# A transformer layer with retrieved experts on one core: 512 by 512 weight tiles, expert rows placed anew, loads a stage ahead

## What was changed

Weight tiles become 512 rows by 512 columns (also 1 MB): four of them make four output blocks, which accumulate side by side in four banks of PSUM; in a merge, four tiles of the gate and two of the branch. The second operand of a rotation or norm is finished four blocks at a time. The picks taken per place change, and the stages on cached keys and values, which took none, now take some. Gains of all norms are loaded once at the start; the decays of retention, the gate weights, the inputs for the residual and the row of the last norm's gain are loaded during the stage before; the last norm reads the sum from SBUF where it read it back from memory.

```diff
+    def get(self, sp, unit, w, k0, col):
+
+        self.free(sp, unit)
+        sp.dma_start(self.slot(unit), w[k0 * P:(k0 + 4) * P, col:col + 4 * P].rearrange("(k p) n -> p k n", p=P)
+                     ).then_inc(self.loaded[unit % SLOTS_W], 16)
...
 def stage_project(...)
...
-        sp.dma_start(n.W.slot(base + j), w[:, col0 + block_of * P:col0 + (block_of + 1) * P].rearrange("(k p) n -> p k n", p=P)
-                     ).then_inc(n.W.loaded[(base + j) % SLOTS_W], 16)
+    def load(sp, u):
+        n.W.get(sp, base + u, w, u % 4 * 4, col0 + u // 4 * 4 * P)
...
-            def product(j):
-                n.W.ready(pe, base + j)
-                if j >= 2:
-                    pe.wait_ge(copied, j - 1)
-                for k in range(KD):
-                    last = nc.tensor.matmul(ps[:, j % 2, 0:C], n.W.slot(base + j)[:, k, :], src[:, k, 0:C],
-                                            start=(k == 0), stop=(k == KD - 1))
+            def product(i, kq):
+                n.W.ready(pe, base + 4 * i + kq)
+                for b in range(4):
+                    if kq == 0 and i:
+                        pe.wait_ge(copied, 4 * i - 3 + b)
+                    for k in range(4):
+                        last = nc.tensor.matmul(ps[:, b, 0:C], n.W.slot(base + 4 * i + kq)[:, k, b * P:(b + 1) * P],
+                                                src[:, 4 * kq + k, 0:C], start=(kq == 0 and k == 0), stop=(kq == 3 and k == 3))
...
+            for i in range(quads + 1):
+                before = in_quad[i - 1] if i else []
+                for kq in range(4):
+                    if i < quads:
+                        G.bg(pace[kq])
+                    if norm and kq < len(before):
+                        scale(before[kq])
...
 def stage_merge
...
+            for i in range(QUADS):
+                G.bg(pace[0])
+                for b in range(4):
+                    j = 4 * i + b
+                    dve.wait_ge(gated, j + 1)
...
+                    if b < 3:
+                        G.bg(pace[1])
...
 def stage_cached_scores, stage_cached_values
...
         @block.vector
         def _(dve):
+            G.bg(pace)
...
 def stage_compress
...
+                G.bg(pace)
...
-            G.bg(pace)
+            G.bg(4 * pace)
...
 def front
...
+            def load_ahead(sp):
+                load_inputs(sp, n, tiles, x)
+                sp.dma_start(grow[:, :], i["norm_ffn"][0].rearrange("(o d) -> o d", o=1).to_broadcast([P, D])).then_inc(n.row_loaded, 16)
...
-        kept = [(n.x1_dram[G.c0 + col:G.c0 + col + rows, :], rows, col) for _s, rows, col in tiles]
...
-        stage_norm(nc, tag("nf"), G, kept, i["norm_ffn"][0], hT, n.ident, keep=rows2, pace=pace["norm"])
+        stage_norm(nc, tag("nf"), G, tiles, n, n.g["norm_ffn"], hT, keep=rows2, held=x, grow=grow, pace=pace["norm"])
...
-        pace = dict(norm=6, project=5, merge=4, small=1, attend=1, compress=4)
+        pace = dict(norm=6, project=(2, 2, 2, 1), merge=(5, 2), small=1, retention=2, states=4, attend=2, compress=1, cached=(16, 13, 8, 5),
+                    memory=(22, 20))
...
-            n.W = WeightRing(es.enter_context(sbuf(nc, "W", [P, SLOTS_W, KD, P], high=True)),
+            n.W = WeightRing(es.enter_context(sbuf(nc, "W", [P, SLOTS_W, 4, 4 * P], high=True)),
```

More of the change, by code:

```diff
@@ L208, in __init__ @@
     def __init__(self, nc, start, end):
-        self.nc, self.holes = nc, [(start, end)]
+        self.nc, self.holes, self.held = nc, [(start, end)], {}
     def take(self, size, high):
@@ L312, in _ @@
             sp.wait_ge(n.s_base, 32)
+        @block.scalar
+        def _(act):
+            for column, gain, per in n.gain_columns:
+                act.dma_start(n.gains[:, column:column + per], gain.rearrange("(k p) -> p k", p=P), allow_slow_non_contiguous=True
+                              ).then_inc(n.gains_loaded, 16)
         @block.vector
@@ L334, in stage_norm, with _ @@
         block = es.enter_context(stage_block(nc))
[L336 to L345, removed]
+        slots = xt.shape[1]
+        gcol = n.gains[:, gain:gain + KD]
+        if held is None:
+            @block.sync
+            def _(sp):
+                for i, (src, rows, _c) in enumerate(tiles):
+                    if i >= 2:
+                        sp.wait_ge(turned, i - 1)
+                    sp.dma_start(xt[0:rows, i % 2, :], src).then_inc(loaded[i % 2], 16)
         @block.scalar
@@ L484, in swap @@
                 last.then_inc(swapped, 1)
[L486 to L495, removed]
+            for i in range(quads + 1):
+                before = in_quad[i - 1] if i else []
+                for kq in range(4):
+                    if i < quads:
+                        product(i, kq)
+                    if norm and kq < len(before):
+                        total(before[kq])
+                    at = kq - 1 if norm else kq
+                    if rope and 0 <= at < len(before):
+                        swap(before[at])
@@ L497, in _ @@
         @block.scalar
         def _(act):
[L499 to L514, removed]
-                last.then_inc(rooted, 1)
-            for i in range(len(order) + 1):
-                f = done[i - 1] if finish and norm and i and order[i - 1][1] is not None else None
-                if f is not None:
-                    square(i - 1, f)
-                if i <= last_pair:
-                    copy(2 * i)
-                if f is not None:
-                    root(f)
-                if i <= last_pair:
-                    copy(2 * i + 1)
+            for i in range(quads):
+                for b in range(4):
+                    if b < 3:
+                        act.wait_ge(product_done, 3 * i + b + 1)
+                    else:
+                        act.wait_ge(n.W.used, base + 4 * i + 4)
+                    nc.scalar.copy(home(4 * i + b), ps[:, b, 0:C]).then_inc(copied, 1)
+                for f in in_quad[i] if norm else ():
+                    act.wait_ge(copied, end_of(f))
+                    if f >= 2:
+                        act.wait_ge(normed, f - 1)
+                    for e in range(2):
+                        last = nc.scalar.activation(sq[:, f % 2, e, :], home(pairs[f][0] + e), ACT.Square)
+                    last.then_inc(squared, 1)
+                for f in in_quad[i] if norm else ():
+                    act.wait_ge(totalled, f + 1)
+                    for e in range(used):
+                        last = nc.scalar.activation(sq[:, f % 2, e, :], psf[:, f % 2, e, 0:C], ACT.Sqrt, scale=1.0 / width,
+                                                    bias=n_eps(nc)[:, :])
+                    last.then_inc(rooted, 1)
@@ L552, in _, with scale @@
-            if finish:
-                dve.wait_ge(const_loaded, consts)
-                if finish.first_scale:
-                    k = 2 if kind == "norm" else 1
-                    nc.vector.tensor_scalar(gn[:, 0:k], gn[:, 0:k], finish.first_scale, None, ALU.mult)
-                    dve.drain()
-            for i in range(len(order) + 1):
-                if finish and i and order[i - 1][1] is not None:
-                    finish_pair(i - 1, done[i - 1])
-                if i <= last_pair:
-                    G.bg(pace)
+            def scale(f):
+                b, g = pairs[f]
+                dve.wait_ge(rooted, f + 1)
+                nc.vector.reciprocal(ro[:, f % 2, 0:used, :], sq[:, f % 2, 0:used, :])
+                dve.drain()
+                for e in range(2):
+                    column = g + e if kind == "norm" else g
+                    last = nc.vector.scalar_tensor_tensor(home(b + e), home(b + e), n.gains[:, column:column + 1],
+                                                          ro[:, f % 2, e % used, :], ALU.mult, ALU.mult)
+                last.then_inc(normed, 1)
+                dve.drain()
@@ new lines, in turn @@
+            def turn(f):
+                b = pairs[f][0]
+                if f == 0:
+                    dve.wait_ge(table_loaded, 48)
+                dve.wait_ge(swapped, f + 1)
+                for e in range(2):
+                    nc.vector.tensor_tensor(ro[:, f % 2, e, :], psf[:, f % 2, e, 0:C], tab[:, P + C:P + 2 * C], ALU.mult)
+                    nc.vector.tensor_tensor(home(b + e), home(b + e), tab[:, P:P + C], ALU.mult)
+                dve.drain()
+                for e in range(2):
+                    last = nc.vector.tensor_tensor(home(b + e), home(b + e), ro[:, f % 2, e, :], ALU.add)
+                last.then_inc(turned, 1)
+                dve.drain()
@@ new lines, in _ @@
+            if norm:
+                dve.wait_ge(n.gains_loaded, n.gains_count)
+            if norm and finish.first_scale and G.index == 0:
+                g = n.gains[:, pairs[0][1]:pairs[0][1] + (2 if kind == "norm" else 1)]
+                nc.vector.tensor_scalar(g, g, finish.first_scale, None, ALU.mult)
+                dve.drain()
+            for i in range(quads + 1):
```

(101 more changed lines are left out.)

261 lines of the change are left out of this document (110 added, 151 removed).

## The computation

```python
h = rms_norm(x, norm_attn)
z = h @ w_in                      # 2048 x 12824: retention, sparse attention, memory queries, gates
branches = stack([retention(...), sparse_attention(...), memory_attention(...)])   # 3 x 1024 wide
up   = einsum('btcw,cwd->btcd', branches, w_branch)
gate = sigmoid(mg.reshape(B, T, 3, 2048))
x = x + einsum('btcd,btcd->btd', gate, up) @ w_out
q = rms_norm(x, norm_ffn) @ peer_wq            # 8 heads, 16 picks each: 128 picks a token
u = peer_u[eid]                                # rows of 2048
act = gelu(einsum('nd,nhkd->nhk', h, u))
x = x + einsum('nhk,nhkd->nd', gate * act, peer_v[eid])
```

## Baseline

| | before |
|---|---|
| median of 3 runs | 6088.28 us (6063.48 to 6117.97) |
| profiled execution's own time | 6071.37 us |
| span | 6069.5 us |
| TensorE busy | 3598.3 us (59%) |
| VectorE busy | 2975.1 us (49%) |
| GpSimd busy | 1921.8 us (32%) |
| moved by DMA | 1528.65 MB, 252 GB/s over the span |
| granted TensorE clock, mean | 0.759 of full speed |

### Its profile

One profiled execution on the slowest core, in us unless ns is written; L12 is line 12 of the kernel. 1 busy time (PEld: TensorE's weight loads), 2 busy tenths in 40 slices (PEclk: granted clock), 3 DMA queues, 4 the chain that ended last, 5 costly groups with the idle time before them and its releaser, 6 DMA issues. The chain is left out here.

```text
span 6069.5 us, 39443 instructions
## 1 busy us (share of the span) xinstructions
PE 3598.3 (59%) x14876; PEld 2850.0 (47%) x14876; DVE 2975.1 (49%) x3782; ACT 371.3 (6%) x906; POOL 1921.8 (32%) x1048
## 2 busy tenths in 40 slices
PE   8889979997165776845377567663540000065666
PEld 7778868786154555733266457553430000022222
DVE  1120330101765554833833461466359999955554
ACT  1000110100000000100110001000000000000000
POOL 0000000000055143421402340344225777756554
PEclk9989979998587787965667786786775555567888
DMA  5535515455299699975735895689756988989998
GB/s 143 145 104 133 142 50 153 128 156 153 73 335 345 205 323 319 327 257 172 276 112 198 292 337 184 235 305 372 237 192 278 379 362 357 371 345 401 411 408 360
DMA packets 891103, 1528.65 MB, mean 252 GB/s; under 512 B 48331, under 2 KB 748075, under 8 KB 753715
## 3 DMA queue, kind: packets, MB, share of 16 engines
q0 software_dynamic: 150336, 1094.78, 44.9%
q1 hardware_dynamic: 710626, 414.58, 24.8%
q10 hardware_dynamic: 29952, 16.78, 0.9%
HBM read 1506.98 MB, written 23.23 MB: 252 GB/s over the span
## 5 line engine op out<-in xcount | busy, mean ns | idle before, releaser
L2014 POOL DMA_INDIRECT ring<-in_peer_u,eid x256 | 481.9, 1882 | 2442.6 <-DVE gate L2104 1596.9
L1888 PE MATMUL m_psg<-hT,W 128*128 128x256 f32 (+1 forms) x3072 | 731.3, 399 | 280.9 <-DMA W<-in_w_in 262.2
L2014 POOL DMA_INDIRECT ring<-in_peer_v,eid x256 | 481.7, 1882 | 1063.3 <-DVE hx L2026 1010.8
L1888 PEld LDWEIGHTS m_psg<-hT,W 128*128 128x128 f32 x3072 | 609.9, 199 | 389.8 <-DMA W<-in_w_in 268.4
L2014 POOL DMA_INDIRECT ring<-in_peer_u,ex_eid x256 | 533.7, 2085 | 307.4 <-DVE ex_gate L2104 121.7
L2026 DVE SCALAR_TENSOR_TENSOR hx<-ring,dots,hx 128x2048 f32<-128x2048 f32 x256 | 602.6, 2354 | 26.8 <-DMA ring<-in_peer_v,eid 11.1
L2021 DVE SCALAR_TENSOR_TENSOR ring<-ring,h 128x2048 f32<-128x2048 f32 x256 | 579.6, 2290 | 37.0 <-DMA ring<-in_peer_u,ex_eid 35.8
L2021 DVE SCALAR_TENSOR_TENSOR ring<-ring,hx 128x2048 f32<-128x2048 f32 x256 | 575.3, 2289 | 40.4 <-DMA ring<-in_peer_u,eid 24.9
L2272 PE MATMUL ex_ps<-ring,ex_wdiag 128*128 128x512 f32 x768 | 401.9, 687 | 265.7 <-DMA ring<-in_peer_v,ex_eid 265.7
L2026 DVE SCALAR_TENSOR_TENSOR ex_x<-ring,ex_dots,ex_x 128x2048 f32<-128x2048 f32 x160 | 376.3, 2352 | 260.1 <-DMA ring<-in_peer_v,ex_eid 244.3
L2014 POOL DMA_INDIRECT ring<-in_peer_v,ex_eid x256 | 399.6, 1561 | 291.4 <-PE ex_ps L2272 196.4
(11 more groups left out here) (481 smaller groups left out, 4353.9 us busy)
## 6 DMA issues: line engine op xcount, KB each, us to landing
W<-in_w_in SPq DMA_DIRECT2D x200, 1024.0 KB, 5.7
W<-in_w_branch SPq DMA_DIRECT2D x96, 512.0 KB, 4.0
W<-in_w_out SPq DMA_DIRECT2D x32, 1024.0 KB, 5.8
W<-in_w_mem_kv SPq DMA_DIRECT2D x16, 1024.0 KB, 5.9
W<-in_peer_wq SPq DMA_DIRECT2D x16, 1024.0 KB, 5.6
ms_keys<-in_cache_mem_k SPq DMA_DIRECT2D x8, 1024.0 KB, 5.0
mv_vals<-in_cache_mem_v SPq DMA_DIRECT2D x8, 1024.0 KB, 5.0
na_x<-in_x_prompt SPq DMA_DIRECT2D x4, 1024.0 KB, 8.1
```

Source lines behind the costliest of these rows:

```text
L1888: last = nc.tensor.matmul(ps_g[:, s, 0:C], n.W.slot(base + 2 * j)[:, k, :], hT[:, k, 0:C], start=(k == 0), stop=(k == 15))
L2014: nc.gpsimd.indirect_dma_start(n.ring[:, pick.slot, :], None, table, bass.IndirectOffsetOnAxis(ids, 0)).then_inc(n.landed[pick.slot], 16)
```

## A guess before measuring

The prediction took the second group as bound by weights arriving late beside gathers of expert rows. Gains of 430, 90 and 40 us against minus 90 were put at net 470 to 540, say 510: 5575 us, range 5400 to 5780.

## Timing with the edit

Run time went down by 5.4%.

The kernel takes 5763.63 us (median of four runs, 5750.86 to 5768.55) where the kernel before took 6089.67 us beside it (also the median of four): a ratio of 0.9461, 95% interval 0.9415 to 0.9506, or 326 us less.

What follows compares the result with a forecast made beforehand.

Steps and rivals of the forecast that it cites:

- The weight stages: Second group's merges and projections: some 380 us and some 240 us over matrix time; 430 of these 620 us expected back.
- a small piece that takes its turn behind a large one: Second group: weights in 512 byte pieces arrive late beside gathers in 8 KB pieces; the change makes the pieces 2 KB.
- Rows moved into other stages: About 110 rows at some 2.4 us move into retention, attention and cached keys, partly fitting idle VectorE time: minus 90 us.
- some contention: Stages receiving moved rows: some contention for their cache loads, named beside the minus 90 us without its own size.
- Early loads: Tables and inputs loaded ahead take most of 83.9 us before the last norm's transposes; with smaller waits of both groups, 90 us.
- Rows left for the last stage: Last stage: rows of the first group no longer left for it, a gain of 40 us.
- The other side: Moved rows bind VectorE and transfers in their stages, merges bound by total bytes keep their length; kernel ends near 6160 us.

## Looking back

### Why the prediction was nearly right, and what was mis-sized

The kernel went from 6089.67 to 5763.63 us, 326 us less, where 5575 us (510 us less) was forecast with a range of 5400 to 5780 us. It lies 16 us inside that range, and partly by luck: the largest term against the change was much too small, and a gain that the sum did not have made up for part of it.

**The main cause.** The kernel is faster because weights now come in pieces of 2 KB instead of 512 bytes while the expert rows are gathered. With the same loads in number (four a tile) and the rows moved, it took 5951 us with small pieces and 5809 us with large ones, and 5764 us with one load a tile. With small pieces, four loads a tile and the rows where they had been it took 6088 us, as the kernel before beside it (6086 us). With large pieces, one load and the rows where they had been it took 5789 us. So the large pieces, with the early loads and the new order of blocks, hold all but about 25 us of the gain. If four loads a tile cost 45 us there too, which was not run, the pieces alone are worth some 254 us, an estimate (6088 less 5789, less 45). Moving the rows was worth 137 us beside small pieces and those 25 us beside large ones, where it gave 178 us in the stages that stream weights and 84.5 us in residual and norm and cost 233 us in the stages that received the rows.

**The weight stages (the prediction: 430 us back of 620 us over their matrix time).** Right in size: 449.5 us. 261 of them came without moving a row, 178 with the rows (both by cuts at the last matrix instruction, which give 439 in all). The mechanism, a small piece that takes its turn behind a large one, is borne out by the packet counts. In 20 us of a merge of the kernel before, the gathers' queue moved 1054 packets and the weights' queue 1073; in 70 us of a merge with 2 KB pieces, 3123 and 3120. One for one, weights get 27 GB/s in pieces of 512 bytes and 88 GB/s in pieces of 2 KB. The Trainium skill says in "DMA: Bandwidth & Descriptors", section "Queues, rings and completion order", that each engine takes turns between its queues a packet at a time. The traces agree in the counts; whether a turn is one piece or several, they do not tell. The third merge with 64 rows in it took 249 us, moving 90 MB at 362 GB/s, where with small pieces (four loads a tile) it took 302 us at 299 GB/s. Of these 54 us, 27 are time that weights hold the engines less (31.5% of 302.4 = 95 us against 27.6% of 248.7 = 69 us), 3 the same for the gathers, and the rest are gaps that closed. A second gain follows, a small one: TensorE's granted clock in the third merge rose from 0.79 to 0.93 of 2.4 GHz, the two levels mixed, and its busy time there fell from 186.8 to 181.9 us.

**Rows moved into other stages (the prediction: minus 90 us for 110 rows).** This is the step that failed. It was 162 rows by the trace's counts: 59 from the merges and 61 from the projections, but also 36 from residual and norm and 4 from the query projection (each count within a row), which the prediction did not move. The stages that received them grew by 258.7 us, 1.6 us a row. The prediction took VectorE's idle time as the measure of what fits. In attention on cached keys that measure did not fail for VectorE: without the rows' bytes, VectorE still doing its 99 us on them, the stage took 161.5 us, as long as before with no rows; with the bytes it took 217.4 us. The cost was the transfers, and the prediction had named them only as "some contention". In attention it was VectorE's own time (167.4 us with the bytes and 168.0 us without), in retention both. Not all of the 258.7 us is the rows: with the rows put back these stages fell by 233 us, and some 20 us of memory attention is TensorE's clock, 81.3 us at 0.50 for a part that took 59.5 us at 0.70. What set the clock there is open.

**Early loads (the prediction: 90 us).** Mis-sized: about 40 us in the two residual and norm stages, and perhaps 8 in retention (126.6 us before, 118.9 us with the rows put back). The 84 us before the last norm's transposes stood in a stage of 141.5 us in which VectorE spent 84.6 us on 36 rows of the first group. With loads early and the rows kept there it took 117.9 us, 24 us less; the first group's, which has no rows, went from 44.9 to 28.7 us. The other 84 us of that stage's 108 came from taking the rows out. The releaser that the profile names for the wait was true, but another chain of nearly the same length stood behind it.

**Rows left for the last stage (the prediction: 40 us).** There were none: the kernel before took its last four rows during the query projection. The last stage grew by 16 us, for which no cause was sought; in the six other kernels it took 1538 to 1550 us.

**The sum.** 430 + 90 + 40 - 90 is 470, and the prediction went on to 510 without a term for the other 40; measured, 326 between the medians and 303 between the profiled spans. The stages with moved rows took back some 170 us more than forecast, early loads and leftover rows gave 90 less, the last stage took 16, and the weight stages gave 20 more. The rows taken out of the residual stage gave 84 that the sum did not have.

**The other side (moved rows bind, merges bound by bytes keep their length, the kernel near 6160 us).** Its first half was true in size (258.7 us), its second was not: with all 64 rows in it the third merge took 249 us with large pieces and 302 us with small ones.

### What to carry to other kernels

Where small and large pieces share the DMA engines, widen the small ones first: in this kernel the same bytes landed sooner, and moving the large stream elsewhere then brought little. To see whether this is the limit, compare the packet counts of the two queues in a stretch where both have work. Before moving background work into an idle stage, ask for both its engine and its bytes; here a stage with idle VectorE but its own loads got longer by the transfers. Before crediting a removed wait with its whole length, add up what else its stage has to do. And before putting a difference between two profiles down to an edit, look at the granted clock of the stage that differs.

### What the runs showed of the hardware that was not expected

- While the gathers' queue (8 KB pieces) and the weights' queue both had work, they moved packets one for one: 1054 and 1073 in 20 us with 512 byte pieces, 3123 and 3120 in 70 us with 2 KB pieces. The weights got 27 and 88 GB/s of 410 and 414 GB/s.
- Splitting each 1 MB weight load into four of 256 KB, with the same pieces, cost 45 us over the kernel (5763.63 to 5808.99 us): some 10 us in each merge with gathers, 10 us up to the second group's first projection, 11 us in retention.
- By the share of time for which its packets held the engines, the weights' queue moves pieces of 512 bytes at 274 GB/s and pieces of 2 KB at 341 GB/s without the gathers' bytes beside it (third merge, 48.8% of 188.0 us and 39.2% of 188.5 us for 25.17 MB), and the gathers' queue its 8 KB pieces at 404 GB/s (48.45 MB in 54.4% of 220.4 us). The Trainium skill, "DMA: Bandwidth & Descriptors", section "Specifications", gives 512 bytes as the least transfer for line rate; the runs here show 512 bytes a fifth below 2 KB.
- The bytes of the first group's rows, with VectorE's work on them kept, still cost 349 us of the changed kernel (5763.63 against 5414.78 us).
- The same 384 matrix instructions on cached memory keys took 59.5 us in two kernels (granted clock 0.70) and 81.3 us in two others (0.50), with TensorE busy all the time.
